# Tile pipelines with rotating PSUM bank pairs in the convolution stages of a hybrid SSD layer

## The edit

The two generators become plain loops. In xBC the projections run two tiles ahead and rotate over four bank pairs; a tile's SiLU is recorded after the next tile's copy; `xsT` holds four tiles instead of two, at another address; all transposes and their evictions come after the last SiLU, in banks 0 and 1. In the gated convolution the three projections of a tile rotate over four bank pairs and are recorded one tile ahead. In the FFN of block 1 the centre tap moves from ScalarE, which read PSUM, to VectorE, which reads the copy in SBUF. The dependency of B on its two halves is tracked apart (`BT0`, `BT1`).

```diff
-        xsT = av(A_P + 38 * KB, BF16, [128, 2, 1024])
+        xsT = av(A_P + 55 * KB, BF16, [128, 4, 1024])
...
-        def xbc_gen(jc):
+        def xbc_proj(jc):
             wv, wb = wx[jc // 4]
+            proj_fm(wv, wb, (jc % 4) * 128, hT, 2 * (jc % 4), B("hT"))
...
+        def xbc_silu(jc):
+            dst, db = xbc_dst(jc)
+            S.op("scalar", lambda e: e.activation(out=dst, in_=accb[:, jc % 2, :], func=AF.Silu),
+                 reads=[B("acc%d" % (jc % 2))], writes=[db])
+        xbc_proj(0)
+        xbc_proj(1)
+        for jc in range(8):
             r = jc % 2
-            pbase = 2 * (jc % 2)
-            proj_fm(wv, wb, (jc % 4) * 128, hT, pbase, B("hT"))
-            yield
+            pbase = 2 * (jc % 4)
...
-            S.op("scalar", lambda e, rp3=rp3, pbase=pbase: e.activation(
+            S.op("scalar", lambda e: e.activation(
                 out=rp3[:, :, 1:L + 1], in_=bank(pbase, 2).rearrange("p (s l) -> p s l", s=nseq), func=AF.Copy),
                 reads=[PB[pbase], PB[pbase + 1]], writes=[rb])
-            yield
...
+            if jc + 2 < 8:
+                xbc_proj(jc + 2)
+            if jc >= 1:
+                xbc_silu(jc - 1)
+            S.op("vector", lambda e: e.tensor_scalar(
                 out=acc3, in0=rp3[:, :, 1:L + 1], scalar1=ppc[:, WCX + jc * 3 + 1:WCX + jc * 3 + 2],
                 scalar2=ppc[:, BCX + jc:BCX + jc + 1], op0=ALU.mult, op1=ALU.add),
                 reads=[rb, B("ppc")], writes=[ab])
             for k in (0, 2):
...
-            S.op("scalar", lambda e, dst=dst, r=r: e.activation(out=dst, in_=accb[:, r, :], func=AF.Silu),
-                 reads=[ab], writes=[db])
-            yield
-            if jc < 6:
-                tb_ = 4 + (jc % 2)
...
-        run_pipe((xbc_gen(jc) for jc in range(8)), depth=2, stagger=2)
+        xbc_silu(7)
+        for jc in range(6):
+            dst, db = xbc_dst(jc)
+            tb_ = jc % 2
+            pT = bank(tb_).bitcast(BF16)
+            for i in range(8):
+                S.op("tensor", lambda e, i=i: e.transpose(
+                    out=pT[:, i * 128:(i + 1) * 128], in_=dst[:, i * 128:(i + 1) * 128], identity=identb[:]),
+                    reads=[db, B("identb")], writes=[PB[tb_]])
+            S.op("scalar", lambda e: e.activation(
+                out=xtok[:, :, jc * 128:(jc + 1) * 128], in_=pT.rearrange("p (i c) -> p i c", i=8), func=AF.Copy),
+                reads=[PB[tb_]], writes=[B("xtok")])
...
-        def mixa_gen(jc):
+        def mixa_proj(jc, which):
+            widx = (0, 2, 1)[which]
+            proj_fm(wA[widx][0], wA[widx][1], jc * 128, hT, 2 * ((3 * jc + which) % 4), B("hT"))
...
+        for w_ in range(3):
+            mixa_proj(0, w_)
+        for jc in range(4):
             r = jc % 2
-            pb0 = 4 * (jc % 2)
...
+            S.op("scalar", lambda e: e.activation(out=acc2[:, r, :], in_=bank(ph, 2), func=AF.Copy),
+                 reads=[PB[ph], PB[ph + 1]], writes=[ab])
+            if jc + 1 < 4:
+                mixa_proj(jc + 1, 0)
+                mixa_proj(jc + 1, 1)
             S.op("vector", lambda e: e.tensor_tensor(
...
+            if jc + 1 < 4:
+                mixa_proj(jc + 1, 2)
...
-            S.op("scalar", lambda e: e.activation(
-                out=a3, in_=pin, func=AF.Identity, scale=ppc[:, WFC + c * 9 + 4:WFC + c * 9 + 5], bias=ppc[:, BFC + c:BFC + c + 1]),
-                reads=[PB[pbase], PB[pbase + 1], B("ppc")], writes=[abD])
+            if tb == 0:
+                S.op("scalar", lambda e: e.activation(
+                    out=a3, in_=pin, func=AF.Identity, scale=ppc[:, WFC + c * 9 + 4:WFC + c * 9 + 5], bias=ppc[:, BFC + c:BFC + c + 1]),
+                    reads=[PB[pbase], PB[pbase + 1], B("ppc")], writes=[abD])
+            else:
+                S.op("vector", lambda e: e.tensor_scalar(
+                    out=a3, in0=ctr, scalar1=ppc[:, WFC + c * 9 + 4:WFC + c * 9 + 5], scalar2=ppc[:, BFC + c:BFC + c + 1],
+                    op0=ALU.mult, op1=ALU.add),
+                    reads=[rb, B("ppc")], writes=[abD])
```

More of the change, by code:

```diff
@@ L467, in process_tb, with xbc_dst @@
         wz = ring_load(*wblock(w_in_d, 1536, 512))
-        def xbc_gen(jc):
+        def xbc_proj(jc):
             wv, wb = wx[jc // 4]
+            proj_fm(wv, wb, (jc % 4) * 128, hT, 2 * (jc % 4), B("hT"))
+        def xbc_dst(jc):
+            if jc < 4:
+                return xsT[:, jc, :], B("xsT%d" % jc)
+            if jc < 6:
+                return BT[:, jc - 4, :], B("BT%d" % (jc - 4))
+            return CT[:, jc - 6, :], B("CT")
+        def xbc_silu(jc):
[5 more added lines that the diff above has]
+        for jc in range(8):
             r = jc % 2
-            pbase = 2 * (jc % 2)
-            proj_fm(wv, wb, (jc % 4) * 128, hT, pbase, B("hT"))
-            yield
+            pbase = 2 * (jc % 4)
             rp3 = rawp[:, r, :].rearrange("p (s l) -> p s l", s=nseq)
@@ L477, in xbc_gen @@
             acc3 = accb[:, r, :].rearrange("p (s l) -> p s l", s=nseq)
-            S.op("scalar", lambda e, rp3=rp3, pbase=pbase: e.activation(
+            S.op("scalar", lambda e: e.activation(
                 out=rp3[:, :, 1:L + 1], in_=bank(pbase, 2).rearrange("p (s l) -> p s l", s=nseq), func=AF.Copy),
                 reads=[PB[pbase], PB[pbase + 1]], writes=[rb])
-            yield
-            S.op("vector", lambda e, rp3=rp3, acc3=acc3, jc=jc: e.tensor_scalar(
+            if jc + 2 < 8:
[3 more added lines that the diff above has]
+            S.op("vector", lambda e: e.tensor_scalar(
                 out=acc3, in0=rp3[:, :, 1:L + 1], scalar1=ppc[:, WCX + jc * 3 + 1:WCX + jc * 3 + 2],
@@ L486, in xbc_gen @@
             for k in (0, 2):
-                S.op("vector", lambda e, rp3=rp3, acc3=acc3, jc=jc, k=k: e.scalar_tensor_tensor(
+                S.op("vector", lambda e, k=k: e.scalar_tensor_tensor(
                     out=acc3, in0=rp3[:, :, k:k + L], scalar=ppc[:, WCX + jc * 3 + k:WCX + jc * 3 + k + 1],
@@ L618, in stage_a @@
                 S.op("tensor", lambda e, g=g: e.matmul(out=bank(0)[:, g * 128:(g + 1) * 128], lhsT=BT[:, g, tok], rhs=CT[:, g, tok], start=True, stop=True),
-                     reads=[B("BT"), B("CT")], writes=[PB0a])
+                     reads=[B("BT%d" % g), B("CT")], writes=[PB0a])
             yield
@@ L756, in process_tb, with mixa_pb @@
             S.op("vector", lambda e, rp3=rp3: e.memset(rp3[:, :, LP - 1:LP], 0.0), writes=[B("rawp%d" % r)])
-        def mixa_gen(jc):
+        def mixa_proj(jc, which):
+            widx = (0, 2, 1)[which]
+            proj_fm(wA[widx][0], wA[widx][1], jc * 128, hT, 2 * ((3 * jc + which) % 4), B("hT"))
+        def mixa_pb(jc, which):
+            return 2 * ((3 * jc + which) % 4)
+        for w_ in range(3):
+            mixa_proj(0, w_)
+        for jc in range(4):
             r = jc % 2
-            pb0 = 4 * (jc % 2)
             tp3 = tpad[:, r, :].rearrange("p (s l) -> p s l", s=nseq)
@@ L764, in mixa_gen @@
             a3 = acc2[:, r, :].rearrange("p (s l) -> p s l", s=nseq)
[L765 to L771, removed]
+            ph, pg, pq = mixa_pb(jc, 0), mixa_pb(jc, 1), mixa_pb(jc, 2)
+            S.op("scalar", lambda e: e.activation(out=acc2[:, r, :], in_=bank(ph, 2), func=AF.Copy),
[3 more added lines that the diff above has]
+                mixa_proj(jc + 1, 1)
             S.op("vector", lambda e: e.tensor_tensor(
[L773 to L776, removed]
+                out=tp3[:, :, 1:L + 1], in0=a3, in1=bank(pg, 2).rearrange("p (s l) -> p s l", s=nseq), op=ALU.mult),
+                reads=[ab, PB[pg], PB[pg + 1]], writes=[tb3])
+            if jc + 1 < 4:
+                mixa_proj(jc + 1, 2)
             S.op("vector", lambda e: e.tensor_scalar(
@@ L783, in mixa_gen @@
                     reads=[tb3, ab, B("ppc")], writes=[ab])
[L784 to L787, removed]
+            S.op("vector", lambda e: e.tensor_tensor(out=catT[:, jc, :], in0=acc2[:, r, :], in1=bank(pq, 2), op=ALU.mult),
+                 reads=[ab, PB[pq], PB[pq + 1]], writes=[B("catT")])
         S.barrier()
```

## What the kernel has to compute

```python
def mixer(h, ...):
    proj = h @ w_in
    hc, gb, gc, z, xbc, dtf, dtb = jnp.split(proj, offs, axis=-1)
    out_a = gb * dwconv1d(gc * hc, w_conv_short)          # gated short convolution, 512 channels
    xbc = jax.nn.silu(dwconv1d(xbc, w_conv_ssd, b_conv_ssd))   # 1024 channels: xs, B, C
    xs, bm, cm = jnp.split(xbc, [...], axis=-1)
    ...                                                   # two SSD scans, forward and backward
    y = rmsnorm(y * jax.nn.silu(z), g_ssd_norm)
    return jnp.concatenate([out_a, y], axis=-1) @ w_out

def layer(x, mod, is_latent, ...):
    h = rmsnorm(x, g_norm1) * (1.0 + scale_m) + shift_m
    x = x + gate_m * mixer(h, ...)
    h2 = rmsnorm(x, g_norm2) * (1.0 + scale_f) + shift_f
    u = h2 @ w_up                                         # 5632 channels
    u = dwconv2d_grid(u, ...) if is_latent else dwconv1d(u, w_ffn_conv[1], b_ffn_conv)
    ug, uv = jnp.split(u, 2, axis=-1)
    return x + gate_f * ((jax.nn.silu(ug) * uv) @ w_down)
```

## The kernel as it stood

| | |
|---|---|
| time, median of 2 runs | 1788.68 us (1788.42 to 1788.94) |
| profiled execution, its own time | 1787.39 us |
| its span on the slowest core | 1785.7 us |
| TensorE busy | 1220.7 us (68%) |
| VectorE busy | 996.1 us (56%) |
| ScalarE busy | 591.1 us (33%) |
| GpSimd busy | 334.8 us (19%) |
| chain that ended last | PE 43%, DVE 26%, DMA 10%, ACT 8%, issue 8%, POOL 4% |

### Profiler output for the unedited kernel

One profiled execution on the slowest core, in us unless ns is written; L12 is line 12 of the kernel. 1 busy time (PEld: TensorE's weight loads), 2 busy tenths in 40 slices (PEclk: granted clock), 3 DMA queues, 4 the chain that ended last, 5 costly groups with the idle time before them and its releaser, 6 DMA issues.

```text
span 1785.7 us, 21151 instructions; the slowest of 8 cores (1772.6 to 1785.7 us)
## 1 busy us (share of the span) xinstructions
PE 1220.7 (68%) x7798; PEld 718.5 (40%) x7798; DVE 996.1 (56%) x1097; ACT 591.1 (33%) x874; POOL 334.8 (19%) x241
## 2 busy tenths in 40 slices
PE   0334564555967999999894971466566967988495
PEld 0112262443433444443332971235443433433395
DVE  0024424553567888899995225432563576789424
ACT  0024313333034544433331024321444035864102
POOL 1100026332000000033333100003442000045310
PEclk9756756777987999999997995775887977999698
DMA  9990210001280310012103975110002381333672
GB/s 164 155 185 26 30 30 1 0 1 24 36 176 1 48 24 1 1 26 45 24 1 34 86 110 187 21 27 15 15 7 36 44 169 24 48 48 48 60 72 96
DMA packets 112166, 95.67 MB, mean 54 GB/s; under 512 B 48320, under 2 KB 105408, under 8 KB 112064
## 3 DMA queue, kind: packets, MB, share of 16 engines
q0 software_dynamic: 98352, 64.00, 27.9%
q1 hardware_dynamic: 13712, 30.32, 5.1%
HBM read 147.82 MB, written 10.49 MB: 89 GB/s over the span
## 4 chain that ended last, share of the span: by engine, by line
PE 43%; DVE 26%; DMA 10%; ACT 8%; issue 8%; POOL 4%; DVEq 1%; ACTq 0%; POOLq 0%; SPq 0%
PE ps L174 43%; DVE sb_arena L174 25%; ACT sb_arena L174 6%; DMA sb_ring<-w_ada 5%; POOL sb_arena L174 4%; DMA sb_arena<-x 3%; ACT L174 2%; DMA sb_ring<-w_down 1%; DMA y<-sb_stage 1%; DVEq L171 1%; ACT sb_small L174 1%; DVE sb_stage L174 1%; ACTq L171 0%; POOL sb_ring L174 0%; POOLq L171 0%
## 5 line engine op out<-in xcount | busy, mean ns | idle before, releaser
L174 DVE SCALAR_TENSOR_TENSOR sb_arena<-sb_arena,sb_ppc 128x1024 f32<-128x1024 f32 x356 | 527.9, 1485 | 61.4 <-ACT sb_arena L174 33.4
L174 PE MATMUL ps<-sb_arena,sb_ring 128*128 128x512 bf16 x2048 | 476.7, 394 | 34.8 <-DVE sb_arena L174 22.1
L174 POOL TENSOR_TENSOR sb_arena<-sb_arena 128x512 bf16<-128x512 bf16 (+2 forms) x154 | 249.3, 1634 | 577.6 <-DVE sb_arena L174 410.4
L174 PEld LDWEIGHTS ps<-sb_arena,sb_ring 128*128 128x128 bf16 x2048 | 205.8, 101 | 309.4 <-issue 95.9
L174 PE MATMUL ps<-sb_ring,sb_arena 128*128 128x128 bf16 (+1 forms) x3264 | 282.4, 250 | 69.5 <-DMA sb_ring<-w_down 46.1
L174 ACT ACTIVATE sb_arena<-sb_arena 128x1024 bf16<-128x1024 f32 (+2 forms) x154 | 140.2, 911 | 548.5 <-DVE sb_arena L174 416.8
L174 PE MATMUL ps<-sb_arena 128*128 128x512 f32 (+3 forms) x926 | 280.8, 457 | 49.5 <-POOL sb_arena L174 23.1
L174 ACT ACTIVATE sb_arena<-ps 128x1024 f32<-128x1024 f32 (+3 forms) x224 | 184.6, 831 | 371.7 <-PE ps L174 305.9
L174 PEld LDWEIGHTS ps<-sb_ring,sb_arena 128*128 128x128 bf16 x3264 | 209.8, 100 | 135.8 <-issue 97.0
L174 PE MATMUL ps<-sb_identb,sb_arena 128*128 128x128 bf16 x416 | 50.1, 290 | 235.6 <-ACT sb_arena L174 142.2
L174 PEld LDWEIGHTS ps<-sb_arena 128*128 128x128 f32 (+1 forms) x926 | 128.4, 160 | 182.1 <-issue 174.4
(11 more groups left out here) (43 smaller groups left out, 472.4 us busy)
## 6 DMA issues: line engine op xcount, KB each, us to landing
sb_ring<-w_up POOLq DMA_DIRECT2D x22, 1024.0 KB, 10.0
sb_arena<-x SPq DMA_DIRECT2D x32, 512.0 KB, 9.4
sb_ring<-w_ada POOLq DMA_DIRECT2D x12, 1024.0 KB, 25.9
sb_ring<-w_in POOLq DMA_DIRECT2D x12, 1024.0 KB, 11.6
sb_ring<-w_down POOLq DMA_DIRECT2D x16, 704.0 KB, 11.3
y<-sb_stage SPq DMA_DIRECT2D x16, 512.0 KB, 2.7
sb_ring<-w_out POOLq DMA_DIRECT2D x4, 1024.0 KB, 10.9
sb_arena<-rowc SPq DMA_DIRECT2D x2, 512.0 KB, 12.1
```

The costliest lines, as they stand in the source:

```text
L174: ins = getattr(h, name_)(*a_, **kw_)
```

## Measured

Change in run time: -2.7%.

The kernel with the change takes 1746.85 us (median of 12 runs) against 1789.7 us of the kernel before; the ratio is 0.9727, with a 95% interval of 0.969 to 0.9764. The profiled execution took 1743.28 us, its span on the slowest core is 1741.7 us. One die ran at a lower clock in three of these twelve runs (1847 to 1878 us), in one of the ten before (1835 us) and in some of the experiments' runs, half of those of the third, for which the profiled execution is given: ratios leave such runs out, medians do not. The ratio agrees with that of the means, 1745.4 to 1794.4 us. Three of the nine runs behind the second took 1800 to 1815 us and lift it by some 5 us; the medians of the same runs, 1745.8 and 1789.5 us, are 43.7 us apart.

The account below looks back on a forecast made before the run. In xBC no engine was full before and VectorE sets the pace after; TensorE bounds the gated convolution, TensorE then VectorE the second block's FFN. 1788.7 - 52 + 22 gave about 1758 us, range 1744 to 1773.

Parts of the forecast that it names:

- The xBC term: xBC stage, both blocks: projections two tiles ahead let VectorE set the pace, about 3.7 us per tile; -52 us.
- The steps behind the last tile: End of xBC stage: last SiLU, six transposes with evictions, dt matmuls in series, from near 189.7 to about 199.
- The gated convolution: Gated convolution: its 192 matmuls already run without a break, so it hardly gains, 0 to 1 us.
- The FFN term: FFN of the second block: VectorE takes the centre tap from ScalarE, 44 times; together about +22 us.
- the first 22 tiles: Second block's early FFN: PE full, VectorE from 2.7 to about 3.65 us against 3.43; +5 us.
- the last 22 tiles: Second block's late FFN: VectorE the limit, 1.7 us more per pair less 0.3 us wait; +15 to +19 us.
- the 25 us that the prediction allowed: Second block's late FFN: up to +25 us if the new operation must wait for GpSimd's multiplication.
- The prediction's way to a slower kernel: FFN tap and GpSimd blocking each other, TensorE at half clock in xBC: about 1850 us; slower by over 2%: 0.03.

Follow-up runs that it names:

- the third: Changed kernel with centre tap back on ScalarE, two xBC bank pairs, and each tile's transposes and eviction inside the loop; profiled execution 1719.82 us.

## Looking back

### Why the prediction had the mechanism right and the gain too small

**The main cause of the outcome is the order in the queues of the xBC stage, above all TensorE's.** Before, the transposes of a pair of tiles stood ahead of the next pair's projections and waited for the whole chain of copy, three tap operations and SiLU; TensorE, ScalarE and VectorE worked largely one after the other, and eight tiles with the `dt` step took 75.8 and 76.2 us in the two blocks. With the projections recorded two tiles ahead it is 47.4 and 47.1 us: 57.5 us less in both. That this is order and not PSUM depth is shown from both sides. With the new order and only the old two bank pairs the time did not move (1726.59 against 1726.63 us with four); with four bank pairs and the old order nothing was gained (ratio to the kernel before 1.0, 0.9982 to 1.0019). Nor is it the moving of the transposes behind the loop: with them back inside, but behind the look-ahead projection, the stage took 43 us, 4 us less still.

The change turned round two queues, and no run separates them: TensorE's (projections ahead of transposes) and ScalarE's (a tile's copy ahead of the SiLU of the tile in front). The trace of the kernel before gives their shares. Of VectorE's waits in block 0, 26.0 us came at the first tile of a pair, behind TensorE's transposes, and 10.0 us at the second, behind a SiLU in ScalarE's queue; the new tail took 8.5 us back. What one order would bring without the other is open; nor was the larger `xsT`, which every run with the new order kept, tried apart. TensorE's clock is part of the first share: from 150 to 180 us the granted clock was 0.71 in the mean before, where TensorE idled 4.01 and 5.15 us ahead of transposes, and 0.90 after, and the stage's 128 projection matmuls took 35.3 us before and 29.4 us after.

The Trainium skill, page "PSUM — Partial Sum Buffer", section "Engine vs sequencer instructions", says that matmuls start and complete in program order. The trace agrees: with four bank pairs and the old order, the next projection started, banks of its own at hand, only after the transposes in front of it, which had waited 5.15 us.

**The xBC term: predicted -52 us, measured -57.5 us.** The step that was mis-sized is VectorE's pace. The prediction added the durations of a tile's operations, 0.81 + 2.68 us, and gaps between them, "about 3.7 us per tile"; the trace shows 3.50 us from one tile's first operation to the next one's. A gap of 0.1 us is there where an operation reads what the one before it wrote (0.81 us long, the next one starts after 0.91 or 0.92 us), but the next tile's first operation starts 2.58 or 2.59 us after a pair that is recorded as 2.67 us: it overlaps the end of it by 0.08 or 0.09 us. Over eight tiles this makes 28.2 us instead of 29.6 us. The steps behind the last tile, put at some 9 us, took 8.5 us (187.60 to 196.12 us). These two give some 2 us per block; about 1 us more lies ahead of the first tap and behind the `dt` addition, outside the stretch that the prediction counted.

**The gated convolution: predicted 0 to -1 us, measured 46.9 to 47.0 us and 46.2 to 47.0 us.** It was bound by TensorE, with 192 matmuls without a break, and still is; looking further ahead has nothing to fill.

**The FFN term: predicted +22 us, measured +14.5 us.** Here the mechanism, VectorE gets work where it is at or near its limit, is shown by the run that left out this part alone: with the tap on ScalarE the stage fell from 209.3 to 193.7 us and the kernel to 1726.63 us, 57 us below the kernel before on the same chip. The size failed in the first 22 tiles. There the prediction had 3.65 us per tile against TensorE's 3.43, "so +5 us"; VectorE's true 3.50 us per tile against 3.45 us before (its pairs of taps at 1523.03 and 1526.48 us in the trace) makes 22 x 0.05 = 1.1 us; from the first tile's taps to the 23rd's the traces show 75.9 us before and 77.1 us after. In the last 22 tiles a pair went from 9.09 to 10.38 us, 11 x 1.29 = 14.2 us, just below the lower end of "+15 to +19" (from the 23rd tile's taps to the last's the traces show 93.8 us before and 107.3 us after); the 25 us that the prediction allowed for a new operation that waits for GpSimd did not come, for the tap keeps its 0.81 us with a multiplication of GpSimd running.

**The sum.** -57.5 + 14.5 = -43.0 us where -30 us was forecast, and both terms erred to the same side, because VectorE's pace stands in both: it makes some 3 us of the miss in xBC, 4 us in the first 22 tiles of the FFN and, from the middle of its range, 3 us in the others; the steps around the xBC loop make the rest. The median of 1746.85 us lies in the range of 1744 to 1773 us, near its lower end; by the ratio, 0.9727 x 1788.68 = 1740 us, it lies 4 us below it. The stages of the traces give 43 us, as do the medians, and the ratio 49 us, with an interval from 42 to 55 us; the difference is no stage's, but that of the runs of 1800 to 1815 us that lift the mean of the kernel before. The chance of 0.30 for a gain over 2% was too low for the same reason as the sum.

The prediction's way to a slower kernel wanted TensorE at half clock all through xBC, and the centre tap and GpSimd's multiplication blocking each other for some 3 us per tile. Neither came. 128 matmuls in 29.43 us are 0.23 us each; the granted clock from 150 to 180 us was 0.90 in the mean, which, between levels of 0.5 and 1.0, is some four fifths of that stretch at the full level of 2.4 GHz, after 5.02 us of idling before the first matmul. The tap kept its 0.81 us, and a late tile's pace rose by no more than that.

### What to carry to other kernels

In a pipeline over in-order queues, look first at what stands at the head of a queue while its engine waits, in each queue of the chain: record the next tile's producer, and the next tile's copy, ahead of any operation that waits for the end of this tile's chain. Buffers deeper than the look-ahead needs bought nothing here, and depth without a new order bought nothing at all. When work moves to another engine, ask in each part of the loop which engine sets the pace there; and take that pace from start to start of a repeating operation, not from durations with gaps added, because at a margin of 0.05 us per tile the difference decides. In a change of several parts, test each alone: the centre tap's move cost some 15 us that the rest of the change had to earn.

### What the runs showed of the hardware that was not expected

Two VectorE operations that do not depend on each other overlap in the records by 0.08 or 0.09 us, where dependent ones stand 0.1 us apart.

VectorE and GpSimd hold each other up in the late FFN, and the records of single operations show which ones. In the kernel after, the first of a tile's two taps takes 2.97 us beside a GpSimd multiplication (1559.56 us), and the second, after the multiplication's end, 1.28 us (1562.63 us), as either does in the early tiles. In the kernel before, a tap that started 0.11 us behind a multiplication took 3.11 us (1592.55 us), while the multiplication, with 2.14 us, was as long as one with VectorE idle (2.13 us, at 1621.18 us in the kernel after). A multiplication that started with 0.98 us of a tap still to run took 2.98 us (1597.26 us before). So the one that starts second is the longer one. It costs a tile some 1.7 us on VectorE with the change (an estimate, 2.97 - 1.28 us), and about as much without it (half of 3.11 + 2.98 - 2 x 1.28 us).

The centre tap of the same shape, with one tensor as input, kept its 0.81 us although the multiplication started 0.31 us into it (1558.64 and 1558.95 us); but that multiplication took 2.50 us, 0.37 us more than with VectorE idle. The Trainium skill, page "GPSIMD Engine Reference", section "1. Specifications", names contention with VectorE operations that have two SBUF inputs or run in a 2-port mode. The trace agrees for the taps with two tensor inputs; for the centre tap it shows the longer multiplication, and no run tells in which mode the tap ran.
